# Every second pair of heads kept in the other half of the partitions: a hymba layer step on one NeuronCore

## The chip, the cores and the metric

One NeuronCore of a Trainium2 chip runs the whole program. The metric is the device time of one execution in microseconds (us), taken as the median of several executions. The engines are TensorE (PE, its weight loads shown apart as PEld), VectorE (DVE), ScalarE (ACT), GpSimd (POOL) and SyncE (SP, which issues most transfers).

## The reference, cut to what matters

One layer of a streaming encoder over 1024 prompt frames, 16 meta tokens and one chunk of 64 sample frames. After a norm and a projection, half of the columns feed an RWKV-7 head group: 8 heads of 64, each with a 64x64 state that is updated token by token.

```
def wkv_step(S, inp):
    r_t, w_t, k_t, v_t, a_t, b_t = inp
    sa = jnp.einsum('bhij,bhj->bhi', S, a_t)
    S = S * w_t[:, :, None, :] + sa[..., None] * b_t[:, :, None, :] + v_t[..., None] * k_t[:, :, None, :]
    return S, jnp.einsum('bhij,bhj->bhi', S, r_t)
...
    wh = heads(decay); S_fin, y = lax.scan(wkv_step, wkv0, (rh, wh, kh, vh, -kk, kk * ah))
```

The other half feeds a sliding-window attention group. Both outputs go through one output projection and a squared-ReLU MLP. All of it is float32.

## The kernel before

The program has three phases: the input projection; the heads (function `tile_heads`); then output projection and MLP. The change is in the heads alone. There the tokens are taken as NT = 9 tiles of 128, and a tile is two chunks of 64, `e` = 0 and 1, which lie in partitions 0 to 63 and 64 to 127 (`chunk[e]`). The 8 heads are four pairs `p`, a head being `2p + hp`. Within a chunk the recurrence is turned into matrices: a strictly triangular 64x64 matrix of each head and chunk (rows written by step `ab`, masked into `Ab[:, 0]`) is inverted, and the inverse, kept transposed in `XT`, is applied to the keys and to a product of values.

One pass of `step(j)` on PE does, in the order of the code (the line numbers are those of the profile):

- five levels of the inversion, `level_p` (L807, L814), `level_t` (L827), then `corner_p` (L837) and `corner_t` (L848). Each product goes to DVE (a mask at L1476, a transpose `Xs` at L1485, the copy `P5` at L1479) or ACT and comes back to PE. Other work of PE stands between the levels as filler: among it the transposes of values and of keys, `turn(j, "tr_v", ...)` and `turn(j, "tr_a", ...)` (L774), ahead of level 4.
- `solve` (L911), between the two corner steps: 16 products of 64x64, one for each head and chunk, of `Ak` with the values, into bank 2 (`z`). ACT copies it at L1275 into the right half of `AZ`; the left half holds the turned keys.
- `apply` (L923): 16 products of `XT` with `AZ`, 128 columns each, into banks 2 and 6 (`wu0`, `wu1`), which ACT copies into `WU` (L1280, two instructions).
- `turn_probs` (L882, L885), `read_inner` (L936, L940, L944), which needs `WU`, then `transfers` (L958 to L964), and near the end of the pass `pairs_b` (L791), which writes the triangles `ab` of the next tile, and the state steps (L973, L981).

Every PE instruction names a part of the array by its operands: the partitions that it reads choose the rows, the partitions that it writes choose the columns. A 64x64 product so takes a quarter, (rows, columns) in halves 0 and 1. In `solve` and `apply` both are `chunk[e]`, so that only the quarters (0,0) and (1,1) work; `pairs`, `read_inner` and `transfers` use all four. A float32 product that is no transpose stands in the trace as two records (MATMUL, with two LDWEIGHTS); a transpose stands as one.

PE runs its instructions in the order of the code. Eight banks of PSUM are shared; the table `SCHEDULE` says which step uses which bank, in turn, and `Fills` counts the fills, so that a step waits until the one ahead of it in its bank has been read. ACT and DVE also run in an order that is written out by hand. On ACT the order from the last corner on is: `corner` (L1229), `prep_exp` (L1169, L1172), `turned_hats` (L1203, L1205), `applied` (L1280). On DVE `products(j, 5)` (L1479) is followed by eleven steps up to `inner` (L1530), then `transfers` (L1537).

Of the kernel before, what the change touches and what calls it, by code (L numbers as in the profile page):

```python
# [9 lines left out]
ACT = mybir.ActivationFunctionType  # L10
AX_X = mybir.AxisListType.X

P = 128
# [498 lines left out]
class Setup:  # L512
# [93 lines left out]
    def tensor(self, pe):  # L606
# [8 lines left out]
        for p in range(4):  # L615
# [56 lines left out]
def tile_heads(nc, s, v, setup, outp, i, o):  # L672
# [38 lines left out]

    def attends(j, e):
        return j + e > 0
# [25 lines left out]
    with nc.Block() as block:  # L739
        @block.tensor  # L740
        def _(pe):
# [34 lines left out]

            def turn_hats(j):
                pe.wait_ge(bh_ok.sem, bh_ok.n(j))
                turn(j, "tr_b", bh[:])
                pe.wait_ge(kh_ok.sem, kh_ok.n(j))  # L780
                turn(j, "tr_k", kh[:])

            def pairs(j, part, lhs):

                for hp in range(2):
                    pe.wait_ge(f.read_of(f"{part}{hp}'"), f.before(f"{part}{hp}'", j - 1))
                for p in range(4):
                    for e in range(2):
                        for hp in range(2):
                            rows = chunk[hp]  # L790
                            mm = pe.matmul(both(out(f"{part}{hp}'")[chunk[e], P * p:P * p + P]), lhs[rows, p, chunk[e]],  # L791
                                           both(ARs[j % 2][rows, p])[:, :, chunk[e]], start=True, stop=True)
                            if p == 3 and e == 1:
                                mm.then_inc(full(f"{part}{hp}'"), 1)

            def heads(g):
                return enumerate(range(g, 8, 2))
# [106 lines left out]
            def solve(j):  # L904

                pe.wait_ge(f.read_of("ak1'"), f.nth("ak1'", j - 1))
                pe.wait_ge(f.read_of("tr_v"), f.nth("tr_v", j))
                pe.wait_ge(f.read_of("z"), f.before("z", j))
                for h in range(8):
                    for e in range(2):  # L910
                        mm = pe.matmul(out("z")[chunk[e], 64 * h:64 * h + 64], Ak[chunk[e], 0, h], vtok[chunk[e], 64 * h:64 * h + 64],  # L911
                                       start=True, stop=True)
                mm.then_inc(full("z"), 1)

            def apply(j):
                pe.wait_ge(f.read_of("tr_a"), f.nth("tr_a", j))
                pe.wait_ge(f.read_of("z"), f.nth("z", j))
                pe.wait_ge(f.read_of("t5"), f.nth("t5", j))
                for g in range(2):
                    pe.wait_ge(f.read_of(f"wu{g}"), f.before(f"wu{g}", j))  # L920
                    for n, h in heads(g):
                        for e in range(2):
                            mm = pe.matmul(out(f"wu{g}")[chunk[e], P * n:P * n + P], XT[chunk[e], h], AZ[chunk[e], h], start=True, stop=True)  # L923
                    mm.then_inc(full(f"wu{g}"), 1)
# [86 lines left out]
            def step(j):  # L1011
# [22 lines left out]
                turn(j, "tr_a", ARs[j % 2][:, :, 0:P])  # L1034
# [103 lines left out]
        def _(act):  # L1138
# [134 lines left out]
            def solved(j):  # L1273
                act.wait_ge(f.full_of("z"), f.nth("z", j))
                act.activation(AZ[:, :, 64:P], h4(out("z")[:]), ACT.Copy).then_inc(read("z"), 1)  # L1275

            def applied(j):
                for g in range(2):
                    act.wait_ge(f.full_of(f"wu{g}"), f.nth(f"wu{g}", j))
                    act.activation(WU[:, group[g]], q4(out(f"wu{g}")[:]), ACT.Copy).then_inc(read(f"wu{g}"), 1)  # L1280
# [1202 lines left out]
```

## Time and profile before

| what | value |
| --- | --- |
| three timed executions | 1514.18, 1515.6, 1516.73 us; median 1515.6 |
| the profiled execution | 1517.51 us, of which the span of the trace is 1515.7 |
| PE busy | 1454.9 us (96%), 15784 MATMUL records |
| DVE, ACT, POOL busy | 720.9, 555.6, 159.7 us |
| mean granted TensorE clock | 0.985 of full speed |
| the heads | about 310 to 605 us of the span |

Nine passes of the heads take 32 to 34 us each. PE shows as busy nearly always, but its records overlap and its ends are modelled: what counts below is when a step starts and what it waited for.

### The profile page before, as it was taken

How to read it: one execution, taken by the hardware profiler on the slowest of the kernel's cores; microseconds unless marked ns; L12 is line 12 of the kernel's file. 1: busy time of each engine (PE TensorE's matmuls, PEld its weight loads, DVE VectorE, ACT ScalarE, POOL GpSimd, SP SyncE). 2: the span in 40 equal slices, each digit the busy share in tenths (PEclk: the TensorE clock that was granted, in tenths of full speed). 3: DMA queues.
4: the chain of work that ended last, by engine and by line, in shares of the span. 5: the costliest groups of instructions: out<-in, count | busy, mean ns of one | idle time of the engine just before them, and what ended most of it. 6: DMA issues, size and time to landing. Idle time of an engine off the chain costs nothing.

```text
span 1515.7 us, 37142 instructions
## 1 busy us (share of the span) xinstructions
PE 1454.9 (96%) x15784; PEld 1386.0 (91%) x15784; DVE 720.9 (48%) x1216; ACT 555.6 (37%) x1105; POOL 159.7 (11%) x171
## 2 busy tenths in 40 slices
PE   6999999689999999899899999999999999999998
PEld 5999999568778887799899999999999999999998
DVE  6113333368777875334553335433354333543335
ACT  7442321236666755523432322223222232222321
POOL 3000000124333432311100000000000000000000
PEclk9999999889999999999999999999999999999999
DMA  7121110100000001321121011110111101111003
GB/s 194 38 52 42 42 42 28 28 10 4 4 4 5 4 18 41 96 84 43 56 71 41 28 55 55 41 42 28 55 55 39 44 28 55 55 36 47 28 0 119
DMA packets 82200, 66.58 MB, mean 44 GB/s; under 512 B 14625, under 2 KB 74187, under 8 KB 82091
## 3 DMA queue, kind: packets, MB, share of 16 engines
q1 hardware_dynamic: 80187, 64.39, 14.3%
q8 instruction: 90, 1.47, 0.4%
q10 hardware_dynamic: 1840, 0.53, 0.2%
q14 instruction: 19, 0.16, 0.0%
q0 software_dynamic: 64, 0.03, 0.0%
HBM read 59.55 MB, written 5.44 MB: 43 GB/s over the span
## 4 chain that ended last, share of the span: by engine, by line
PE 50%; DVE 0%; ACT 0%; issue 0%
PE bank L106 17%; PE bank L108 17%; PE bank L107 16%; PE bank L2385 1%; DVE xn L2094 0%; ACT upper L2101 0%; DVE proj L2313 0%; DVE a_low L2107 0%; PE bank L2072 0%; ACT proj L2082 0%; DVE hT L2302 0%; ACT proj L2084 0%; DVE r_low L2107 0%
## 5 line engine op out<-in xcount | busy, mean ns | idle before, releaser
L106 PE MATMUL bank<-upper,w_first 128*128 128x384 f32 (+1 forms) x840 | 276.8, 330 | 4.3 <-DVE a_low L2107 2.9
L108 PE MATMUL bank<-upper,w_first 128*128 128x384 f32 (+1 forms) x840 | 275.1, 328 | 0.0
L2302 DVE TENSOR_TENSOR hT<-hT,bank 128x384 f32<-128x384 f32 (+1 forms) x384 | 198.6, 531 | 122.2 <-PE bank L108 119.6
L106 PE MATMUL bank<-u_hi,dw_hi 128*128 128x384 f32 (+1 forms) x768 | 250.7, 326 | 0.0
L108 PE MATMUL bank<-u_hi,dw_lo 128*128 128x384 f32 (+1 forms) x768 | 250.4, 326 | 0.0
L107 PE MATMUL bank<-u_lo,dw_hi 128*128 128x384 f32 (+1 forms) x768 | 250.3, 326 | 0.0
L2295 DVE TENSOR_TENSOR u_lo<-xn,u_hi 128x320 fp32r<-128x320 f32 (+1 forms) x96 | 51.5, 537 | 295.5 <-ACT u_hi L2257 295.5
L106 PEld LDWEIGHTS bank<-upper,w_first 128*128 128x128 f32 x840 | 158.6, 189 | 5.6 <-DVE a_low L2107 3.2
L106 PE MATMUL bank<-x_hi,w_hi 128*128 128x384 f32 (+1 forms) x480 | 160.2, 334 | 0.0
L108 PEld LDWEIGHTS bank<-upper,w_first 128*128 128x128 f32 x840 | 158.5, 189 | 0.0
L107 PE MATMUL bank<-x_lo,w_hi 128*128 128x384 f32 (+1 forms) x480 | 158.4, 330 | 0.0
L108 PE MATMUL bank<-x_hi,w_lo 128*128 128x384 f32 (+1 forms) x480 | 158.2, 330 | 0.0
L106 PEld LDWEIGHTS bank<-u_hi,dw_hi 128*128 128x128 f32 x768 | 144.2, 188 | 0.0
L107 PEld LDWEIGHTS bank<-u_lo,dw_hi 128*128 128x128 f32 x768 | 144.2, 188 | 0.0
L108 PEld LDWEIGHTS bank<-u_hi,dw_lo 128*128 128x128 f32 x768 | 144.2, 188 | 0.0
L2239 ACT ACTIVATE dw_hi<-proj 128x1024 fp32r<-128x1024 f32 x32 | 32.2, 1054 | 303.6 <-PE bank L108 303.0
L107 PE MATMUL bank<-r_low,w_first 128*128 128x384 f32 (+1 forms) x420 | 137.8, 328 | 0.0
L107 PE MATMUL bank<-a_low,w_first 128*128 128x384 f32 (+1 forms) x420 | 137.2, 327 | 0.0
L2249 ACT ACTIVATE proj<-bank 128x320 f32<-128x320 f32 (+1 forms) x96 | 45.4, 473 | 212.1 <-PE bank L108 212.1
L244 ACT ACTIVATE proj<-bank 128x384 f32<-128x384 f32 (+3 forms) x60 | 28.6, 478 | 172.2 <-PE bank L108 172.1
L106 PEld LDWEIGHTS bank<-x_hi,w_hi 128*128 128x128 f32 x480 | 90.4, 188 | 0.9 <-DVE x_lo L336 0.2
L107 PEld LDWEIGHTS bank<-x_lo,w_hi 128*128 128x128 f32 x480 | 90.4, 188 | 0.7
(304 smaller groups left out, 2370.1 us busy)
## 6 DMA issues: line engine op xcount, KB each, us to landing
w_stage<-in_w_up SPq DMA_DIRECT2D x32, 512.0 KB, 4.5
proj<-in_w_down SPq DMA_DIRECT2D x32, 512.0 KB, 4.2
proj<-in_x SPq DMA_DIRECT2D x18, 512.0 KB, 5.4
w_stage<-in_w_in SPq DMA_DIRECT2D x16, 512.0 KB, 3.8
w_stage<-in_w_in SPq DMA_DIRECT2D x8, 256.0 KB, 4.5
out_y_prompt<-w_stage SPq DMA_DIRECT2D x4, 512.0 KB, 2.6
w_stage<-in_w_out SPq DMA_DIRECT2D x6, 256.0 KB, 2.9
w_stage<-in_w_out SPq DMA_DIRECT2D x12, 128.0 KB, 3.8
```

The source lines that it names most:

```text
L106: pe.matmul(out, hi, x_hi, start=first, stop=False)
L107: pe.matmul(out, hi, x_lo, start=False, stop=False)
L108: return pe.matmul(out, lo, x_hi, start=False, stop=last)
L244: act.activation(proj[:, bass.ds(u, 1), c:c + n].rearrange("p a n -> p (a n)") if not isinstance(u, int) else proj[:, u, c:c + n], bank[3 ...
L2239: act.activation(dw_hi[:, h], d_stage[:, h], ACT.Copy).then_inc(dwh.sem, 1)
L2249: act.activation(relu[:, e, 0:n], bank[k][:, 0:n], ACT.Relu).then_inc(up_read.sem, 1)
L2295: dve.tensor_tensor(u_lo[:, h, c:c + n], u32[:, e, 0:n], u_hi[:, h, c:c + n].bitcast(F32), ALU.subtract).then_inc(u_lo_ok.sem, 1)
L2302: dve.tensor_tensor(hT[:, m, c:c + n], hT[:, m, c:c + n], bank[dn_bank(b, j)][:, 0:n], ALU.add).then_inc(dn_add.sem, 1)
L2385: mm = pe.transpose(bank[y_bank(t) + m // 4][0:P - lo, P * (m % 4):P * (m % 4) + P], hT[:, m, P * t + lo:P * t + P], ident[:])
```

## The change

The triangles of the odd pairs (heads 2, 3, 6 and 7) are kept with their chunks swapped: chunk 0 in partitions 64 to 127 and chunk 1 in 0 to 63. For that

- `pairs` writes the odd pairs' triangle half of `ab` to the other half of the partitions; the half against the queries stays. One product of 128 columns becomes two of 64;
- `turn_keys` replaces the turn of the keys: for an odd pair, instead of one transpose, two products with the identity, each with one chunk's 64 columns as weights, that write to the other half;
- `solve` reads from `chunk[e]` and writes to `chunk[e ^ odd]`, into two banks (`z0` in bank 2, `z1` in bank 0), and its order alternates between even and odd pairs; ACT copies it in two instructions;
- `apply` reads from `chunk[e ^ odd]` and writes to `chunk[e]`, `wu0` now holding the even pairs and `wu1` the odd ones, again in alternation.

```diff
--- before.py
+++ after.py
@@ -620,7 +620,7 @@
 
 SCHEDULE = [("p1", 5), ("cen^", 3), ("t1", 6), ("pt1^", 1), ("pm1^", 4), ("p2", 5), ("s0a", 2), ("s0b", 7), ("vt", 0),
             ("t2", 6), ("o1^", 4), ("p3", 5), ("kk'", 1), ("asq", 1), ("t3", 6), ("tr_v", 2), ("tr_a", 7), ("p4", 5),
-            ("var^", 1), ("t4", 6), ("bon", 4), ("p5", 5), ("z", 2), ("t5", 6), ("tr_b", 7), ("tr_k", 1), ("s1a", 0), ("s1b", 5),
+            ("var^", 1), ("t4", 6), ("bon", 4), ("p5", 5), ("z0", 2), ("z1", 0), ("t5", 6), ("tr_b", 7), ("tr_k", 1), ("s1a", 0), ("s1b", 5),
             ("wu0", 2), ("wu1", 6), ("pt0", 4), ("pm0", 7), ("q0", 1), ("q1", 3), ("gate^", 5), ("tg0", 0), ("tg1", 2), ("o0", 6),
             ("ab0'", 7), ("ab1'", 4), ("st0", 0), ("ak0'", 6), ("ak1'", 5), ("y0", 1), ("zw''", 7), ("za''", 4), ("st1", 2), ("y1", 3)]
 
@@ -709,6 +709,10 @@
 
         return ap.rearrange("p (x t) -> p x t", x=2)
 
+    def of_pairs(tile, odd):
+
+        return tile[:].rearrange("p (a b c) d -> p b a c d", a=2, b=2)[:, odd]
+
     def attends(j, e):
         return j + e > 0
 
@@ -774,6 +778,18 @@
                     mm = pe.transpose(out(name)[:, P * p:P * p + P], src[:, p], ident[:])
                 mm.then_inc(full(name), 1)
 
+            def turn_keys(j):
+                pe.wait_ge(f.read_of("tr_a"), f.before("tr_a", j))
+                A = ARs[j % 2][:, :, 0:P]
+                for p in range(4):
+                    to = out("tr_a")[:, P * p:P * p + P]
+                    if p % 2:
+                        for e in range(2):
+                            mm = pe.matmul(to[chunk[1 - e]], A[:, p, chunk[e]], ident[:], start=True, stop=True)
+                    else:
+                        mm = pe.transpose(to, A[:, p], ident[:])
+                mm.then_inc(full("tr_a"), 1)
+
             def turn_hats(j):
                 pe.wait_ge(bh_ok.sem, bh_ok.n(j))
                 turn(j, "tr_b", bh[:])
@@ -788,13 +804,14 @@
                     for e in range(2):
                         for hp in range(2):
                             rows = chunk[hp]
-                            mm = pe.matmul(both(out(f"{part}{hp}'")[chunk[e], P * p:P * p + P]), lhs[rows, p, chunk[e]],
-                                           both(ARs[j % 2][rows, p])[:, :, chunk[e]], start=True, stop=True)
+                            to, keys, queries = out(f"{part}{hp}'"), lhs[rows, p, chunk[e]], both(ARs[j % 2][rows, p])[:, :, chunk[e]]
+                            if part == "ab" and p % 2:
+                                pe.matmul(to[chunk[1 - e], P * p:P * p + 64], keys, queries[:, 0], start=True, stop=True)
+                                mm = pe.matmul(to[chunk[e], P * p + 64:P * p + P], keys, queries[:, 1], start=True, stop=True)
+                            else:
+                                mm = pe.matmul(both(to[chunk[e], P * p:P * p + P]), keys, queries, start=True, stop=True)
                             if p == 3 and e == 1:
                                 mm.then_inc(full(f"{part}{hp}'"), 1)
-
-            def heads(g):
-                return enumerate(range(g, 8, 2))
 
             def level_p(j, l):
 
@@ -905,23 +922,31 @@
 
                 pe.wait_ge(f.read_of("ak1'"), f.nth("ak1'", j - 1))
                 pe.wait_ge(f.read_of("tr_v"), f.nth("tr_v", j))
-                pe.wait_ge(f.read_of("z"), f.before("z", j))
-                for h in range(8):
-                    for e in range(2):
-                        mm = pe.matmul(out("z")[chunk[e], 64 * h:64 * h + 64], Ak[chunk[e], 0, h], vtok[chunk[e], 64 * h:64 * h + 64],
-                                       start=True, stop=True)
-                mm.then_inc(full("z"), 1)
+                for odd in range(2):
+                    pe.wait_ge(f.read_of(f"z{odd}"), f.before(f"z{odd}", j))
+                for n in range(4):
+                    for odd in range(2):
+                        h = 4 * (n // 2) + 2 * odd + n % 2
+                        for e in range(2):
+                            mm = pe.matmul(out(f"z{odd}")[chunk[e ^ odd], 64 * n:64 * n + 64], Ak[chunk[e], 0, h],
+                                           vtok[chunk[e], 64 * h:64 * h + 64], start=True, stop=True)
+                        if n == 3:
+                            mm.then_inc(full(f"z{odd}"), 1)
 
             def apply(j):
                 pe.wait_ge(f.read_of("tr_a"), f.nth("tr_a", j))
-                pe.wait_ge(f.read_of("z"), f.nth("z", j))
+                for odd in range(2):
+                    pe.wait_ge(f.read_of(f"z{odd}"), f.nth(f"z{odd}", j))
+                    pe.wait_ge(f.read_of(f"wu{odd}"), f.before(f"wu{odd}", j))
                 pe.wait_ge(f.read_of("t5"), f.nth("t5", j))
-                for g in range(2):
-                    pe.wait_ge(f.read_of(f"wu{g}"), f.before(f"wu{g}", j))
-                    for n, h in heads(g):
+                for n in range(4):
+                    for odd in range(2):
+                        h = 4 * (n // 2) + 2 * odd + n % 2
                         for e in range(2):
-                            mm = pe.matmul(out(f"wu{g}")[chunk[e], P * n:P * n + P], XT[chunk[e], h], AZ[chunk[e], h], start=True, stop=True)
-                    mm.then_inc(full(f"wu{g}"), 1)
+                            mm = pe.matmul(out(f"wu{odd}")[chunk[e], P * n:P * n + P], XT[chunk[e ^ odd], h], AZ[chunk[e ^ odd], h],
+                                           start=True, stop=True)
+                        if n == 3:
+                            mm.then_inc(full(f"wu{odd}"), 1)
 
             def read_inner(j):
 
@@ -1031,7 +1056,7 @@
                     pe.sem_inc(full("asq"), 1)
                 level_t(j, 3)
                 turn(j, "tr_v", v_in(j))
-                turn(j, "tr_a", ARs[j % 2][:, :, 0:P])
+                turn_keys(j)
                 level_p(j, 4)
                 if not first:
                     out_var(j - 1, j)
@@ -1271,13 +1296,16 @@
                 act.activation(yq[:], yq[:], ACT.Exp, scale=-0.5).then_inc(yrs.sem, 1)
 
             def solved(j):
-                act.wait_ge(f.full_of("z"), f.nth("z", j))
-                act.activation(AZ[:, :, 64:P], h4(out("z")[:]), ACT.Copy).then_inc(read("z"), 1)
+                for odd in range(2):
+                    act.wait_ge(f.full_of(f"z{odd}"), f.nth(f"z{odd}", j))
+                    act.activation(of_pairs(AZ, odd)[:, :, :, 64:P], out(f"z{odd}")[:, 0:256].rearrange("p (a c d) -> p a c d", a=2, c=2),
+                                   ACT.Copy).then_inc(read(f"z{odd}"), 1)
 
             def applied(j):
-                for g in range(2):
-                    act.wait_ge(f.full_of(f"wu{g}"), f.nth(f"wu{g}", j))
-                    act.activation(WU[:, group[g]], q4(out(f"wu{g}")[:]), ACT.Copy).then_inc(read(f"wu{g}"), 1)
+                for odd in range(2):
+                    act.wait_ge(f.full_of(f"wu{odd}"), f.nth(f"wu{odd}", j))
+                    act.activation(of_pairs(WU, odd), out(f"wu{odd}")[:].rearrange("p (a c d) -> p a c d", a=2, c=2),
+                                   ACT.Copy).then_inc(read(f"wu{odd}"), 1)
 
             def y_out(j):
                 if j > 0:
```

On PE, the keys' turn and what follows it, in the pass of the second tile (`AR1` holds its keys and queries), before:

```order
L774 MATMUL bank2<-ident,proj 128x128 x4
L774 MATMUL bank7<-ident,AR1 128x128 x4
L814 MATMUL bank5<-Xs,Ad 64x32 x16
L994 MATMUL bank1<-yq,ones_bd 128x512
L827 MATMUL bank6<-XTs,Pm 32x32 x32
L768 MATMUL bank4<-RK,rk_bd 128x128 x4
L837 MATMUL bank5<-Xs,Ab 32x32 x16
L911 MATMUL bank2<-vtok,w_stage 64x64 x16
L848 MATMUL bank6<-XTs,P5 64x32 x16
```

and now (`w_stage` is the memory in which `Ak` lies):

```order
L778 MATMUL bank2<-ident,proj 128x128 x4
L790 MATMUL bank7<-ident,AR1 128x128
L788 MATMUL bank7<-ident,AR1 64x128 x2
L790 MATMUL bank7<-ident,AR1 128x128
L788 MATMUL bank7<-ident,AR1 64x128 x2
L831 MATMUL bank5<-Xs,Ad 64x32 x16
L1019 MATMUL bank1<-yq,ones_bd 128x512
L844 MATMUL bank6<-XTs,Pm 32x32 x32
L772 MATMUL bank4<-RK,rk_bd 128x128 x4
L854 MATMUL bank5<-Xs,Ab 32x32 x16
L931 MATMUL bank2<-vtok,w_stage 64x64 x2
L931 MATMUL bank0<-vtok,w_stage 64x64 x2
```

The four transposes of the keys have become two transposes and four products of half the width, in turn, and `solve` goes to two banks in turns of two; nothing else in this place has changed its order.

On PE, the pairs of the next tile, first eight products of `ab`, before:

```order
L791 MATMUL bank7<-AR1,Bt 64x128
L791 MATMUL bank4<-AR1,Bt 64x128
L791 MATMUL bank7<-AR1,Bt 64x128
L791 MATMUL bank4<-AR1,Bt 64x128
L791 MATMUL bank7<-AR1,Bt 64x128
L791 MATMUL bank4<-AR1,Bt 64x128
L791 MATMUL bank7<-AR1,Bt 64x128
L791 MATMUL bank4<-AR1,Bt 64x128
```

and now, the same two pairs:

```order
L812 MATMUL bank7<-AR1,Bt 64x128
L812 MATMUL bank4<-AR1,Bt 64x128
L812 MATMUL bank7<-AR1,Bt 64x128
L812 MATMUL bank4<-AR1,Bt 64x128
L809 MATMUL bank7<-AR1,Bt 64x64
L810 MATMUL bank7<-AR1,Bt 64x64
L809 MATMUL bank4<-AR1,Bt 64x64
L810 MATMUL bank4<-AR1,Bt 64x64
L809 MATMUL bank7<-AR1,Bt 64x64
L810 MATMUL bank7<-AR1,Bt 64x64
L809 MATMUL bank4<-AR1,Bt 64x64
L810 MATMUL bank4<-AR1,Bt 64x64
```

Each product of an odd pair is two now, one after the other from the same rows of the array into different columns.

## Rows read from the trace of the kernel before

**Rows 1.** Windows, eight passes: us; busy of PE, PEld, DVE, ACT, POOL; PEclk.

```profile
309.94:343.91 33.97, 28.93 (x924) 24.92 (x925) 20.67 (x39) 15.54 (x34) 8.33 (x9) 0.85 0.02 4
...
538.75:570.68 31.93, 31.00 (x974) 25.34 (x971) 25.30 (x49) 21.29 (x54) 12.84 (x14) 1.00 0.11 33
sum 260.74, PE 252.74 PEld 208.75 DVE 199.84 ACT 161.24 POOL 97.85; mean PE 31.59 PEld 26.09 DVE 24.98 ACT 20.16 POOL 12.23
```

**Rows 2.** Timeline of PE around the turn of the keys: start, us, tiles, count.

```profile
451.89 0.66 PE L774 MATMUL bank<-ident,proj 128*128 128x128 f32 x4
452.38 0.60 PE L774 MATMUL bank<-ident,AR 128*128 128x128 f32 x4
452.91 0.30 PE L814 MATMUL bank<-Xs,Ad 64*64 64x32 f32 x4
```

**Rows 3.** Timeline of all engines, the same pass: transposes of DVE and level 2.

```profile
444.38 0.45 DVE L1485 STREAM_TRANSPOSE Xs<-bank 128x256 f32<-128x256 f32 x1
...
445.02 1.01 PEld L814 LDWEIGHTS bank<-Xs,Ad 64*64 64x64 f32 x32 [0.20 <-DVE Xs L1485]
...
452.00 0.45 DVE L1485 STREAM_TRANSPOSE Xs<-bank 128x256 f32<-128x256 f32 x1 [0.72 <-PE bank L827]
...
457.53 0.42 DVE L1479 COPY P<-bank 128x256 f32<-128x256 f32 x1 [0.69 <-PE bank L837]
```

**Rows 4.** Timeline of PE from solve to read_inner.

```profile
457.41 1.15 PE L911 MATMUL bank<-vtok,w_stage 64*64 64x64 f32 x32
458.49 1.12 PE L848 MATMUL bank<-XTs,P 32*64 32x32 f32 x32
...
461.10 1.93 PE L923 MATMUL bank<-AZ,XT 64*64 64x128 f32 x32
462.96 0.66 PE L882 MATMUL bank<-ident,Pr 128*128 128x128 f32 x4
463.45 0.27 PE L885 MATMUL bank<-ident,Pq 128*64 128x128 f32 x1
463.72 0.34 PE L936 MATMUL bank<-Ab,WU 64*64 64x64 f32 x8
463.88 0.29 PE L940 MATMUL bank<-Ab,WU 64*64 64x64 f32 x8
464.00 0.30 PE L944 MATMUL bank<-w_stage,vtok 64*64 64x64 f32 x8
```

**Rows 5.** Timeline of PE after the heads: transposes, then products into half the columns.

```profile
620.38 0.50 PE L1999 MATMUL bank<-ident,proj 128*128 128x128 f32 x3
620.81 0.65 PE L899 MATMUL bank<-PT,vtk 128*64 128x256 f32 x4
```

**Rows 6.** Timeline of ACT, the same pass.

```profile
458.61 0.60 ACT L1275 ACTIVATE AZ<-bank 128x512 f32<-128x512 f32 x1 [1.25 <-PE bank L911]
459.65 0.39 ACT L1229 ACTIVATE XT<-bank 128x256 f32<-128x256 f32 x1 [0.45 <-PE bank L848]
...
462.57 1.09 ACT L1280 ACTIVATE WU<-bank 128x512 f32<-128x512 f32 x2
```

**Rows 7.** Windows, columns as in Rows 1: ACT from L1229 on; then read_inner to the next pass.

```profile
459.65:463.67 4.02, 4.02 (x61) 3.47 (x61) 3.84 (x9) 3.92 (x8) 3.60 (x4) 1.00 0.01 4
463.72:474.76 11.04, 10.94 (x358) 9.68 (x357) 9.22 (x17) 3.45 (x14) 6.16 (x7) 1.00 0.02 5
```

**Rows 8.** Instructions of L923 (apply), who waited for it: us, times.

```profile
  ACT WU L1280: 0.5, 2
```

**Rows 9.** Timeline of DVE, the same pass: transfers.

```profile
468.39 0.76 DVE L1537 TENSOR_TENSOR Tr<-bank,Tr 128x256 f32<-128x256 f32 x2 [0.98 <-PE bank L964]
```

**Rows 10.** Timeline of PE: attend's last products, then pairs_b.

```profile
468.80 0.54 PE L901 MATMUL bank<-PTm,vmt 64*64 64x128 f32 x5
...
469.18 0.28 PE L901 MATMUL bank<-PTm,vmt 64*64 64x128 f32 x2
469.23 0.98 PE L791 MATMUL bank<-AR,Bt 64*64 64x128 f32 x28
```

## The prediction

> **What bounds the kernel now.** I read the windows of single passes first, then the timeline of each engine through one pass, the one from 441.85 to 474.76 us, and last what a step waited for. A pass takes 31.93 us where nothing disturbs it; the eight passes whose start and end I know take 260.74 us, and the first of them ran at a mean clock of 0.85 [rows 1]. PE shows as busy throughout, so its share says nothing; what counts is who is waited for at three places.
>
> Around the turn of the keys PE itself is late. The last transpose of DVE that level 4 needs ends at 452.45, and PE follows such a result by 0.19 us (444.83 to 445.02), so level 4 could start at 452.64. It starts at 452.91, when PE is through with the eight transposes [rows 2, 3]. Work added there lands on the path whole.
>
> At the last corner two things come together. `solve` starts at 457.41 and the next step, L848, at 458.49, and that step also needs the copy of DVE that ends at 457.95 [rows 3, 4].
>
> From L848 to `read_inner` it is ACT that decides. ACT waits 0.45 us for L848, and from then on it is busy for 3.92 of 4.02 us, until its last copy of `WU`; `read_inner` starts 0.06 us later, at 463.72 [rows 4, 6, 7]. `apply` (461.10 to 462.96 [rows 4]) runs beside this chain: in all nine passes together ACT waited for it 0.5 us, in two of them [rows 8]. From `read_inner` to the next pass PE is busy for 10.94 of 11.04 us and never out of work, so a delay there is again a delay of everything [rows 7].
>
> **The turn of the keys: +0.64 us a pass.** Four transposes become two transposes and four products of 64 columns of weights, in turn. What does a change between these kinds cost? Within a kind, the 128-column records follow each other by 0.11 us ((0.60 - 0.27) / 3, with 0.27 as the length of one record); from the last transpose, which starts at 452.71, to the 64x64 products of L814 it is 0.20 [rows 2, 4]. The nearest row to the new pattern comes after the heads, transposes followed by products into half of the columns: the last transpose starts at 620.61, the product at 620.81, again 0.20 [rows 5]. Against that stands one place where nothing is lost: L885, with 64 columns of weights behind full transposes, starts 0.10 after the last of them [rows 4]. L885 is itself a transpose and writes from partition 0 on; the new products are of L899's kind, so I go by [rows 5]. After such a change the first record also takes some 0.05 us more: the first four transposes of [rows 2] take 0.66, the second four 0.60.
>
> The two products of a pair go to different column halves and run side by side, as L899 does: its four records of 256 columns take 0.65 us, where one after the other they would need four times 0.22 [rows 5]. They are two records each, so a pair takes 0.16, and 0.20 to the next kind. In sum from the first key transpose to level 4: 0.20 + (0.16 + 0.20) + (0.20 + 0.05) + (0.16 + 0.20) = 1.17, against 0.53 now [rows 2]: +0.64. The other bound, no loss at any of the changes, is 0.11 + 0.22 + 0.11 + 0.11 + 0.20 = 0.75, or +0.22.
>
> The Trainium skill, "TensorEngine Tiling (Array Packing)", section "Tiling Modes", says that a change of the tiling mode drains TensorE, while a change of the tile alone does not. By that rule the sum is the one with 0.20 at each change; the trace agrees with it in [rows 5] and not at L885 [rows 4].
>
> DVE moves back by the same 0.64, since its copy at L1479 waits for the corner behind it. That costs nothing more: before `transfers` DVE has 0.98 us of waiting for PE [rows 9].
>
> **Solve: -0.35.** Its 32 records run on two quarters. `read_inner`, with products of the same size on four, takes 0.12 us for 8 records (463.88 to 464.00) [rows 4]; 32 would take 0.48, half of the 0.96 that `solve` takes now, and L848 could start 0.48 earlier. But it cannot start ahead of the copy at L1479, which does not move against `solve`'s start: 457.95 + 0.19 = 458.14, and 458.49 - 458.14 = 0.35. I take 0.35; the bounds are 0 (below) and 0.48. ACT's copy becomes two instructions, perhaps 0.78 for 0.60 us (L1229 has half of the columns and takes 0.39). They lie in ACT's waits around L1275, 1.25 ahead and 0.45 behind [rows 6]; without that cover it would be 9 x 0.18 = 1.6 us in all. Bank 0, which `z1` now takes, is next wanted by the scores, behind L848 and eight transposes of PE; ACT has read it by then.
>
> **Apply: nothing.** At the four-quarter pace its 1.86 us become about 0.93. The start of `read_inner` is set by ACT, and ACT's chain begins with L848: it comes 0.35 earlier against the rest, whatever `apply` takes. What is late next is only PE itself, which stands idle for the 0.9 us saved. The 0.5 us of [rows 8] are the most that can come back; the first pass ran slow [rows 1] and pays more for its turn of the keys, up to 0.6. I set these two against each other.
>
> **Pairs: +0.06.** Eight of the 16 products of `ab` are split. 28 records of 128 columns take 0.98 - 0.27 = 0.71, or 0.026 each [rows 10]; at 0.015 for 64 columns the 16 records that become 32 take 0.48 instead of 0.42. The other bound is two quarters only, `solve`'s present 0.030: 0.96, +0.54. The order of the code goes through all four quarters, so I take the first.
>
> **Sum.** Nine passes of 0.64 - 0.35 = 0.29 are 2.6, eight `ab` of 0.06 are 0.5: +3.1 us. The profiled execution took 1517.5, so 1520.6 by its own time. It stands 1.9 over the median of the timed ones, 1515.6, and against that the forecast is 1518.7.
>
> **Rivals.**
> The first ends on the other side, not slower: **the changes of kind cost nothing**, as at L885. Then a pass has 0.22 - 0.35 + 0.06 = -0.07, in all -0.6, and the time is 1515.0. It decides if a change costs less than about 0.03 of the 0.15 (0.09 of draining, 0.05 for the first record) that I count three times a pass. The changes in [rows 2, 5] speak against it, L885 for it. Chance 0.17.
>
> **The split pairs lose their overlap.** Two products in a row now read the same rows of the array, where the code before changed rows at each product. If such neighbours wait for each other, `ab` takes +0.54 instead of +0.06, and 8 x 0.48 = 3.8 more: 1522.5. Against it: L901 has products that all read the same 64 partitions and write to alternating halves; its seventh record starts 0.38 us after the first (468.80 to 469.18), 0.063 each, where a quarter alone needs 0.11 [rows 10]. Chance 0.12. The Trainium skill, "TensorE: Matmul & The Clock Gate", section "Part 3: Packing small matmuls", lets a weight load overlap running products only when the row group differs. By that rule this rival would be the case; the rows of L901 do not agree with it.
>
> **The uneven waits go.** Eight passes at 31.93 would be 255.4, 5.3 less than they take; the first pass's clock accounts for 2.0, and 3.3 are pauses of PE that fall in some passes and not in others. If the new spacing of PE's work lost them all, 1515.4; alone that is no gain, and only together with the first rival does it come to less than 1512.6. Chance 0.12, and 0.04 that they grow by as much (1522).
>
> **The quarters don't help.** If `solve` keeps its pace, a pass costs 0.70 and all 1521.8. `read_inner` speaks against it. Chance 0.05.
>
> **How the numbers follow.** My forecast has 0.50, with its own range 1517.3 to 1520.2 from the 0.48 bound for `solve`, the 0.5 of [rows 8] and the first pass. About 0.2%, 3.0 us, is what a measurement can tell from no change, so the forecast lies right on that bound: a little over half of it counts as slower, together with the lost overlap, the idle quarters and longer pauses 0.46. The rest of it, the first rival and the lost pauses give 0.47 for no difference; faster by over 0.2% is the first rival with fewer pauses, 0.07. The range leaves out the far end of the lost overlap and the faster corner: 1514.7 to 1521.9.
>
> **What would show it.** Right: from the first key transpose to level 4 about 1.17 us instead of 0.53, with gaps of 0.20 at each change of kind; `solve` to L848 about 0.73 instead of 1.08, with the copy at L1479 as the last to arrive; `apply` half as long and, behind it, a wait of PE for `WU` of about 0.9 us a pass; undisturbed passes of about 32.3 us. Wrong: transposes and half products 0.11 apart; a start of `read_inner` that comes by more than 0.35 closer to `solve`; `ab` of 1.4 us and more.

## The result, and the profile after

| | median of six executions, us | range |
| --- | --- | --- |
| before, beside it | 1516.27 | 1514.18 to 1517.84 |
| after | 1523.47 | 1521.38 to 1526.78 |

The ratio is 1.0047, with an interval of 1.0033 to 1.0062: the change made the kernel slower by 7.2 us, where 3.1 were forecast, and 1523.5 lies above the range. The profiled execution took 1526.78 us, of which the span is 1525.0, at a mean clock of 0.981.

The windows of the eight passes (columns as in [rows 1]): the first, the second, the longest and the sum.

```profile
309.89:345.45 35.56, 28.47 (x946) 23.55 (x946) 21.24 (x40) 15.57 (x35) 8.19 (x9) 0.86 0.02 4
345.45:377.85 32.40, 31.25 (x1013) 25.22 (x1009) 25.03 (x48) 20.71 (x53) 12.53 (x14) 1.00 0.02 5
...
477.76:511.74 33.98, 32.06 (x1013) 25.64 (x1009) 25.54 (x49) 20.69 (x53) 12.87 (x14) 1.00 0.02 4
...
sum 267.82, PE 249.50 PEld 200.78 DVE 198.87 ACT 161.28 POOL 98.21; mean PE 31.19 PEld 25.10 DVE 24.86 ACT 20.16 POOL 12.28
```

The sum is 7.1 us above the 260.74 of before, but PE is busy for 3.2 us *less* in it. So PE does not work longer, it stands still longer, and passes of the same work differ by 1.6 us at a full clock.

PE around the turn of the keys, in the pass from 444.08 to 477.76 (start, us, tiles, count), against [rows 2]:

```profile
454.95 0.66 PE L778 MATMUL bank<-ident,proj 128*128 128x128 f32 x4
455.44 0.27 PE L790 MATMUL bank<-ident,AR 128*128 128x128 f32 x1
455.65 0.44 PE L788 MATMUL bank<-ident,AR 128*64 128x128 f32 x4
456.02 0.33 PE L790 MATMUL bank<-ident,AR 128*128 128x128 f32 x1
456.27 0.44 PE L788 MATMUL bank<-ident,AR 128*64 128x128 f32 x4
456.64 0.54 PE L831 MATMUL bank<-Xs,Ad 64*64 64x32 f32 x12
```

From the first key transpose to level 4 it is 1.20 us instead of 0.53. The first transpose is followed after 0.21, level 4 starts 0.20 after the last product began, and the second transpose takes 0.33 for 0.27: each change of kind costs what [rows 5] showed.

PE from `solve` to `read_inner` in the same pass, against [rows 4]:

```profile
461.15 0.69 PE L931 MATMUL bank<-vtok,w_stage 64*64 64x64 f32 x32
461.77 1.12 PE L865 MATMUL bank<-XTs,P 32*64 32x32 f32 x32
...
464.38 1.05 PE L946 MATMUL bank<-AZ,XT 64*64 64x128 f32 x32
465.37 0.66 PE L899 MATMUL bank<-ident,Pr 128*128 128x128 f32 x4
465.86 0.27 PE L902 MATMUL bank<-ident,Pq 128*64 128x128 f32 x1
466.99 0.34 PE L961 MATMUL bank<-Ab,WU 64*64 64x64 f32 x8 [0.85 <-ACT WU L1307]
```

`solve` (L931) takes 0.62 to the next step instead of 1.08, `apply` (L946) 0.99 instead of 1.86. But `read_inner` (L961) then waits for ACT's `WU`, and from L865 to `read_inner` it is 5.22 as before (5.23). Who was last at L865, `solve` or the copy of DVE ([rows 3])? All engines there:

```profile
461.26 0.42 DVE L1507 COPY P<-bank 128x256 f32<-128x256 f32 x1 [0.69 <-PE bank L854]
...
461.77 0.83 PEld L865 LDWEIGHTS bank<-XTs,P 32*64 32x64 f32 x26
461.77 0.94 PE L865 MATMUL bank<-XTs,P 32*64 32x32 f32 x26
461.88 0.66 ACT L1301 ACTIVATE AZ<-bank 128x256 f32<-128x256 f32 x2 [1.03 <-PE bank L931]
```

The copy ends at 461.68 and L865 starts 0.09 later. But the last product of `solve` (a record is 0.22 us long) began at 461.62, 0.15 ahead of L865, and before it was the same 0.15 (458.34 to 458.49 [rows 4]), though the copy had then been ready for 0.54 us. How soon PE can follow DVE shows in the kernel before, where PE stood idle for a result of DVE:

```profile
569.93 0.69 DVE L1468 STREAM_TRANSPOSE X<-XT 128x512 f32<-128x512 f32 x1
570.68 0.41 PEld L807 LDWEIGHTS bank<-X,Ab 32*32 32x32 f32 x38 [0.80 <-DVE X L1468]
```

That is 0.06 us. So the copy was ready in time, by some 0.03, and `solve` itself still set the start of L865. The two copies of `z` take ACT 0.66 us for 0.60 [rows 6], inside its waits.

What the sum did not have are rows like these, of PE's weight loads in two passes of the kernel after:

```profile
341.31 0.36 PEld L1006 LDWEIGHTS bank<-Qm,Ha 64*64 64x64 f32 x7
342.85 0.36 PEld L1006 LDWEIGHTS bank<-Qm,Ha 64*64 64x64 f32 x9 [1.19 <-issue]
...
444.08 0.59 PEld L824 LDWEIGHTS bank<-X,Ab 32*32 32x32 f32 x59
445.87 0.14 PEld L824 LDWEIGHTS bank<-X,Ab 32*32 32x32 f32 x5 [1.20 <-issue]
```

In the middle of a step whose operands are all there, PE stops for over a microsecond, and the profile names nothing that it waited for ("issue"). The kernel before has such pauses too:

```profile
337.13 0.23 PEld L964 LDWEIGHTS bank<-vtok,ktok 64*64 64x64 f32 x7
338.67 0.13 PEld L964 LDWEIGHTS bank<-vtok,ktok 64*64 64x64 f32 x1 [1.31 <-issue]
```

Where do they stand? I numbered PE's instructions in the order of the trace (weight loads, MATMULs and semaphore instructions each as one). This is my own count, of gaps over 0.2 us from the start of one weight load to the next within a step, eight of the nineteen in the kernel after:

```
resumes at   line    gap    number of the instruction
342.85       L1006   1.32   20 x 256 + 87
411.67       L824    0.73   37 x 256 + 86
445.87       L824    1.30   45 x 256 + 87
474.75       L812    0.49   52 x 256 + 87
508.52       L812    0.79   60 x 256 + 86
541.19       L812    0.43   68 x 256 + 87
575.02       L812    0.73   76 x 256 + 86
579.65       L824    1.44   77 x 256 + 86
```

They come at one number in every 256. A pass is 2009 such instructions before, 39 short of eight blocks, so that the boundaries wander by 39 from pass to pass; after, the 46 that the split products (of `ab` and of the keys' turn) and two more waits add make it 2055, seven over eight blocks, and the boundaries fall on the same steps in pass after pass. The page shows a queue for instructions (queue, packets, MB, share):

```profile
q8 instruction: 92, 1.51, 0.4%
```

These are packets of 16.4 KB. In the heads there are 68 of them, about one for each block, and PE resumed 2.2 to 2.9 us after the start of one in all nineteen pauses. Places without a pause agree: counted over the heads of all fourteen kernels below, wherever a read began between two of these numbers, PE passed the second one 2.1 us or more after the read had begun, whether it paused there or not.

### The profile page after: what moved, and what is told of

Read it like the earlier page. It is cut to its first block, busy times and chain, and to the rows that moved or that the text cites. A ratio compares the mean times of both kernels' runs of the same rounds, so it can differ in the third digit from the quotient of the medians.

```text
span 1525.0 us, 37565 instructions
## 1 busy us (share of the span) xinstructions
PE 1450.5 (95%) x15982; PEld 1375.1 (90%) x15982; DVE 719.5 (47%) x1216; ACT 555.6 (36%) x1114; POOL 159.6 (10%) x171
## 4 chain that ended last, share of the span: by engine, by line
PE 50%; DVE 0%; ACT 0%; issue 0%
PE bank L106 16%; PE bank L108 16%; PE bank L107 16%; PE bank L2413 1%; DVE xn L2122 0%; ACT upper L2129 0%; DVE proj L2341 0%; DVE a_low L2135 0%; PE bank L2100 0%; ACT proj L2110 0%; DVE hT L2330 0%; ACT proj L2112 0%; DVE r_low L2135 0%
```

## The experiments

The table gives the comparison and, from the profiled execution, three numbers of my own count: the time of passes 2 to 8 (start of the second to start of the ninth), the pauses in them (gaps as above, from 0.15 us on, less 0.02 each), and the rest for one pass. The first pass is left out, since its clock differs (0.85, 0.86); passes 2 to 8 ran at a granted clock of 1.00 in every kernel.

| kernel | median us | ratio to before | passes 2 to 8 | pauses | rest a pass |
| --- | --- | --- | --- | --- | --- |
| before | 1516.27 | | 226.8 | 5.0 | 31.68 |
| after | 1523.47 | 1.0047 [1.0033, 1.0062] | 232.3 | 8.9 | 31.91 |
| after_shift32 | 1523.56 | 1.0039 [1.0024, 1.0054] | 231.7 | 7.7 | 31.99 |
| after_shift192 | 1529.87 | 1.0072 [1.0059, 1.0086] | 228.8 | 5.4 | 31.93 |
| before_shift192 | 1529.39 | 1.0078 [1.0056, 1.01] | 226.2 | 4.4 | 31.69 |
| after_pad192 | 1514.67 | 1.0001 [0.999, 1.0013] | 227.6 | 3.9 | 31.96 |
| turn_only | 1521.67 | 1.0032 [1.0019, 1.0046] | 230.1 | 3.3 | 32.41 |
| split_only | 1517.11 | 1.0014 [1.0003, 1.0025] | 223.6 | 0.9 | 31.81 |
| turn_grouped | 1521.31 | 1.0043 [1.0028, 1.0057] | 227.9 | 6.1 | 31.68 |
| grouped_pad192 | 1514.67 | 0.999 [0.9979, 1.0] | 224.7 | 3.7 | 31.57 |
| act_cross | 1512.18 | 0.9988 [0.9978, 0.9998] | 220.0 | 1.7 | 31.19 |
| act_cross_pad128 | 1523.62 | 1.0046 [1.003, 1.0061] | 230.8 | 10.8 | 31.43 |
| apply_two_pad192 | 1517.69 | 1.0003 [0.999, 1.0015] | 225.2 | 1.6 | 31.94 |
| solve_two_pad192 | 1519.79 | 1.0021 [1.0009, 1.0034] | 228.9 | 3.3 | 32.23 |

The kernels before of the three groups, each on another chip, ran at 1517.12 (the shifts and turn_only), 1514.62 (after_pad192, turn_grouped, act_cross, split_only) and 1516.55 (grouped_pad192, act_cross_pad128, apply_two_pad192, solve_two_pad192), so ratios are compared, not medians.

Three limits of these columns. They come from one execution each, which lies up to 5 us from the median (grouped_pad192: 1509.69 against 1514.67). The ratio also holds what lies outside passes 2 to 8: from the start of the ninth pass to the end the executions take 940.1 to 947.9 us, with a clock of 0.83 to 1.00 in the first 40 us of that; so split_only can be 3.2 us shorter in passes 2 to 8 and still have a ratio of 1.0014. And the rest of a pass keeps the pauses that fall between two steps, which the count leaves out: the seventh pass of after_pad192 stops for 0.74 us at 532.45, at the same number of 256. The passes of act_cross and act_cross_pad128 are the same work and differ by 0.24 in it (31.19, 31.43). So differences under about 0.2 in the rest say little by themselves, and rows stand beside those that are used.

**Moving the blocks with waits.** My theory was that the place of the blocks makes the pauses; the rival, that the added work itself takes the time.

```diff
-            pe.wait_ge(s["wa_in"].sem, 32)
+            for _ in range(192):
+                pe.wait_ge(s["wa_in"].sem, 32)
             prep_z(0)
...
+            for _ in range(192):
+                pe.wait_ge(s["wa_in"].sem, 32)
             pairs_b(0)
```

All but the first of these waits are already met, and PE issues them ahead of the first pass. Two in a row become one instruction, so that the trace shows 95 and 94 of them, some 192 in all; in the kernel with 32 in place of 192 it shows 15 and 14, some 32 in all.

> The same with 32 extra instructions. Theory A: the pauses move to worse places, 2 to 4 us more of them, 1525 to 1527 us, ratio about 1.006 to 1.007. Rival B: 1523 us, as the changed kernel.

> The changed kernel with 192 extra instructions on TensorE ahead of the first pass (waits that are already met), in places where TensorE has 7 and 9 us of idle time. Nothing in the nine passes differs. Theory A (the loss beyond the working of the prediction is pauses of TensorE that stand at every 256th instruction of its stream, and the place of these in a pass decides how long they are): the pauses move to other places of each pass, and of the 12.2 us that they sum to in the changed kernel about 5 are left; time near 1516.5 us, ratio to before about 1.000. Rival B (the pauses belong to the denser work itself, where they stand in the program): same time as the changed kernel, about 1523 us, ratio 1.005, or up to 1 us more.

> The kernel before with the same 192 extra instructions ahead of the first pass. Its pass has 2009 instructions on TensorE, 39 less than 8 times 256, so the places of the pauses wander through the pass from pass to pass, and a shift of all of them should change little. Theory A: within 1.5 us of before, ratio 0.999 to 1.001. A rival by which the extra waits themselves cost or gain time would show it here.

With 192 the pauses in passes 2 to 8 fell from 8.9 to 5.4 us, as the theory has it, but the time rose: the first pass started at 321.80 instead of 309.89. The waits took PE about 20 us (0.11 for one instruction), and its idle time there hid only part of them. 32 of them moved it to 312.43 and left pauses and time about as they were, where I had expected worse. So the time of these runs decides nothing, and I had no rule good enough to say what a given shift does. The rest of a pass did not move, in either kernel (31.91, 31.93; 31.68, 31.69).

**Moving them with products.** 48 products of 32x32, 192 instructions, into a bank that is free, while PE waits for its first tile:

```diff
+            pe.wait_ge(f.read_of("ab0'"), f.before("ab0'", -1))
+            for _ in range(48):
+                pe.matmul(out("ab0'")[0:32, 0:32], ident[0:32, 0:32], ident[0:32, 0:32], start=True, stop=True)
```

> The changed kernel with 48 small dummy products (192 instructions of TensorE, about 1 us) ahead of the first pass, where TensorE waits 9 us anyway, in place of waits, which cost 12 us of start there. Nothing in the passes differs. Theory A (pauses at every 256th instruction, their length set by where they fall): the eight passes from the first start of level 1 to the ninth take 262 to 265 us instead of 267.8, and the time is 3 to 6 us under the changed kernel's, 1517.5 to 1520.5 us, ratio 1.001 to 1.003. Rival B (the loss belongs to the work where it stands): 267 to 268.5 us for the eight passes, ratio 1.0045 to 1.006.

The first pass started at 310.03, so these cost 0.1 us, and no pass has other work than after. The ratio went from 1.0047 to 1.0001, 7.0 us and more than I expected, and the pauses in passes 2 to 8 from 8.9 to 3.9: the place of the blocks alone is worth nearly as much as the whole measured difference of 7.2 us. The clock does not explain it: 0.86 and 0.85 in the first pass, 1.00 in passes 2 to 8 of both.

**The parts alone.** turn_only is the kernel before with four half products for two of its transposes, each to its own half; split_only splits the eight `ab` products and leaves them in their half.

```diff
-                turn(j, "tr_a", ARs[j % 2][:, :, 0:P])
+                turn_keys(j)
```

```diff
+                            if part == "ab" and p % 2:
+                                pe.matmul(to[chunk[e], P * p:P * p + 64], keys, queries[:, 0], start=True, stop=True)
+                                mm = pe.matmul(to[chunk[e], P * p + 64:P * p + P], keys, queries[:, 1], start=True, stop=True)
```

> The kernel before with only the turn of the keys changed: for odd pairs two products with the identity in place of a transpose, but written to their own half, so that all else is as before and the output is the reference's. By the working of the prediction 0.64 us a pass more from the first key transpose to level 4 (1.17 to 1.20 instead of 0.53), 9 x 0.64 = 5.8 us, plus or minus 2 for pauses that move: 1520 to 1524 us, ratio 1.0025 to 1.005. Rival (the change of kind is free or hidden): ratio 1.000 to 1.0015.

> The kernel before with only the odd pairs' products of ab split in two, each written to its own half, so that all else is as before. From the first to the last record of ab 0.06 us more by the prediction's working, or 0.5 if products that read the same rows in succession waited for each other. By the first 0.5 us in all, plus or minus 3 for pauses that move (2041 instructions a pass, 7 less than 8 times 256, so that they stay in place): ratio 0.9985 to 1.0025; by the second 4 us more, ratio 1.002 to 1.005.

The rest of a pass rose by 0.73 us with the turn (0.64 in the sum, 0.67 in the rows) and by 0.13 with the split (0.06 in the sum). 0.13 is also what the traces show from the first product of `ab` to the first state step, 0.94 us before and 1.07 after:

```profile
469.07 0.32 PE L791 MATMUL bank<-AR,Bt 64*64 64x128 f32 x1
...
470.01 0.22 PE L973 MATMUL bank<-Ha,Tr 64*64 64x64 f32 x1
```

```profile
472.12 0.32 PE L812 MATMUL bank<-AR,Bt 64*64 64x128 f32 x1
...
473.19 0.61 PE L998 MATMUL bank<-Ha,Tr 64*64 64x64 f32 x14
```

The split pairs did not lose their overlap, which would have been 0.54.

**The turn, grouped.** The order of the pairs is 0, 2, 1, 3, so that the kind changes twice instead of four times:

```diff
-                for p in range(4):
+                for p in (0, 2, 1, 3):
```

> The changed kernel with the turn of the keys in the order 0, 2, 1, 3: both transposes first, then the four half products, so that there is one change of kind ahead of level 4 instead of three. The number of instructions is the same, so the pauses keep their places. Theory (each change costs 0.15 us): from the first key transpose to level 4 about 0.89 us instead of 1.20, 9 x 0.3 = 2.7 us less, 1520 to 1521.5 us, ratio about 1.003. Rival (what costs is the products, not the changes): 1.2 us as before, ratio 1.0047.

> after with the 48 small products of after_pad192 and with the keys' pairs turned in the order 0, 2, 1, 3, so that the shape changes twice and not four times in a pass. Theory A (each change of shape costs 0.15 to 0.2 us on the path): from the first turn of the keys to level 4 0.89 us, not 1.20, and about 0.3 us less in each pass than after_pad192: eight passes 258 to 259.5 us, ratio 0.998 to 0.9995. Rival (level 4 waits for something else, or the pauses move again): eight passes within 0.8 us of the 261.2 of after_pad192 and ratio 1.000 or above.

In turn_grouped level 4 starts 0.90 after the first key transpose (417.94 to 418.84), as the theory has it, but the ratio stayed at 1.0043, where about 1.003 was expected. With the blocks moved, PE in one pass of grouped_pad192:

```profile
417.14 0.66 PE L778 MATMUL bank<-ident,proj 128*128 128x128 f32 x4
417.63 0.38 PE L790 MATMUL bank<-ident,AR 128*128 128x128 f32 x2
417.94 0.66 PE L788 MATMUL bank<-ident,AR 128*64 128x128 f32 x8
418.53 0.65 PE L831 MATMUL bank<-Xs,Ad 64*64 64x32 f32 x16
```

Level 4 starts 0.90 after the first key transpose instead of 1.20, and the rest of a pass is 0.39 less than in after_pad192. The ratios, 0.999 and 1.0001, have intervals that overlap; it is the rows that show the saving.

**The keys crossed by ACT.** PE transposes the four pairs as before, and ACT, which copies them anyway, writes the odd ones to the other half of the partitions in two instructions:

```diff
-                turn_keys(j)
+                turn(j, "tr_a", ARs[j % 2][:, :, 0:P])
...
+            def turned_odd(j):
+                for e in range(2):
+                    last = act.activation(of_pairs(AZ, 1)[chunk[1 - e], :, :, 0:64], keys(1)[chunk[e]], ACT.Copy)
+                last.then_inc(read("tr_a"), 1)
```

> The changed kernel, but the keys are turned by four transposes again, and the swap of the odd pairs' halves is left to ScalarE: it copies the even pairs as before and, after its copies of level 4, the odd pairs in two instructions that read one half of the partitions and write the other. The output is the reference's. Theory: the turn of the keys costs 0.53 us again, solve keeps its gain of 0.45, and ScalarE has idle time for the two copies, so a pass without pauses is 0.3 to 0.45 us shorter than before. With pauses of 5 to 12 us in all 1511 to 1519 us, ratio 0.997 to 1.002. Rival (ScalarE's extra copies delay its chain to read_inner): no gain over the changed kernel, ratio 1.004 or more.

ACT in one pass of act_cross, the second crossed copy and the copies of `z`:

```profile
485.82 0.38 ACT L1219 ACTIVATE AZ<-bank 64x256 f32<-64x256 f32 x1
486.39 0.66 ACT L1297 ACTIVATE AZ<-bank 128x256 f32<-128x256 f32 x2 [0.19 <-PE bank L919]
487.45 0.38 ACT L1250 ACTIVATE XT<-bank 128x256 f32<-128x256 f32 x1 [0.41 <-PE bank L853]
```

The crossed copies fill the wait ahead of `z` (1.03 us in after, 0.19 here). The rest of a pass is 31.19, 0.72 less than after, and with few pauses the ratio is the lowest of all, 0.9988, its interval just under 1. Then the same kernel with 32 of the small products (128 instructions) ahead of the first pass:

> act_cross with 32 small products (128 instructions of TensorE) ahead of the first pass, which come before anything that the passes wait for; nothing in a pass changes. Theory A (the pauses of TensorE stand at every 256th instruction of its stream, and their place in a pass decides their length): the same program with its blocks begun elsewhere falls into worse places; the eight passes rise from 254.5 us to 259 to 263, the pauses from 6.3 us by some 4 to 8, ratio to before 1.002 to 1.005. Rival (the gain of act_cross is only the work taken from TensorE, and the place of the blocks is no matter): the ratio stays at 0.998 to 0.9995 and the eight passes within 1 us of 254.5.

Windows of act_cross, the sixth pass and the sum:

```profile
470.53:501.83 31.30, 30.44 (x1006) 24.96 (x1002) 25.77 (x49) 21.15 (x55) 12.82 (x14) 1.00 0.02 4
...
sum 254.52, PE 240.97 PEld 197.93 DVE 200.81 ACT 164.29 POOL 97.53; mean PE 30.12 PEld 24.74 DVE 25.10 ACT 20.54 POOL 12.19
```

and of act_cross_pad128:

```profile
474.77:508.32 33.55, 31.21 (x1007) 25.31 (x1003) 25.90 (x49) 21.15 (x55) 12.85 (x14) 1.00 0.02 4
...
sum 263.91, PE 244.26 PEld 199.41 DVE 201.01 ACT 164.49 POOL 97.83; mean PE 30.53 PEld 24.93 DVE 25.13 ACT 20.56 POOL 12.23
```

The weight loads in that pass of act_cross_pad128 show one of its pauses:

```profile
477.88 0.43 PEld L819 LDWEIGHTS bank<-Xs,Ad 64*64 64x64 f32 x12 [0.20 <-DVE Xs L1513]
478.73 0.60 PEld L819 LDWEIGHTS bank<-Xs,Ad 64*64 64x64 f32 x18 [0.41 <-issue]
```

The passes have the same instructions and the eight take 9.4 us more; the ratio rises by 0.0058. That is more than I expected of it, and the rival (no matter where the blocks lie) is out.

**Two quarters again.** Each of `apply` and `solve` in after_pad192 with all even pairs first, then the odd ones:

```diff
-                for n in range(4):
-                    for odd in range(2):
+                for odd in range(2):
+                    for n in range(4):
```

> after_pad192 with apply in the old order, the even pairs' products first and then the odd pairs', so that it uses two quarters at a time again; the number of instructions is the same. Theory A (apply's saving lies behind ScalarE's copies of WU): apply takes 1.86 us again and not 0.98, the wait before the read of the inner part shrinks by the same, and the time stays: ratio 1.000 within 0.0015, eight passes within 1 us of 261.2. Rival (the four quarters pay in apply): 0.88 us more in each of 9 passes, 8 us, ratio 1.005 and eight passes 268.

PE in a pass of apply_two_pad192:

```profile
462.05 1.55 PE L946 MATMUL bank<-AZ,XT 64*64 64x128 f32 x32
463.53 0.66 PE L899 MATMUL bank<-ident,Pr 128*128 128x128 f32 x4
464.02 0.27 PE L902 MATMUL bank<-ident,Pq 128*64 128x128 f32 x1
464.65 0.35 PE L961 MATMUL bank<-Ab,WU 64*64 64x64 f32 x8 [0.36 <-ACT WU L1310]
```

`apply` takes 1.48 (not the 1.86 expected: products of the second half begin while the last of the first half still run), the wait before `read_inner` shrinks by the same 0.49 (0.85 to 0.36), and the rest of a pass stays (31.94, 31.96). The saving of `apply` is worth nothing here.

> after_pad192 with solve in the old order, two quarters at a time. Theory A (solve's saving is on the path): solve takes 1.08 us again and not 0.63, 0.35 to 0.455 us more in each of 9 passes, some 3 to 4 us: ratio 1.002 to 1.003, eight passes 264 to 265 us. Rival (ScalarE's copies of z start after the first half, so that the old order hides half of it): under 1.5 us, ratio 1.000 to 1.001.

PE in a pass of solve_two_pad192:

```profile
491.35 0.97 PE L931 MATMUL bank<-vtok,w_stage 64*64 64x64 f32 x32
492.25 1.12 PE L865 MATMUL bank<-XTs,P 32*64 32x32 f32 x32
```

`solve` takes 0.90 (again not the full 1.08), 0.28 more than in after, and the rest of a pass is 0.27 more. The saving of `solve` is on the path whole; the ratio rises by 0.002, as expected, though the two intervals just overlap.

## Why the prediction was wrong

The sign was right, and so was the path for the turn, `apply` and the pairs; the time was not, because one step was left standing on an assumption.

**The step that failed: "The uneven waits".** The prediction saw 3.3 us of pauses "that fall in some passes and not in others", took them over unchanged into its sum, and gave 0.04 to their growing by as much. What makes them was not asked, and the 3.3 was itself too small: the 31.93 us of a pass "where nothing disturbs it" held pauses already. With them counted out a pass before takes 31.68, and the pauses of passes 2 to 8 were 5.0. They stand at every 256th instruction of PE, so a change that adds 46 instructions to each pass must move them. In passes 2 to 8 they grew from 5.0 to 8.9 us, in the eight passes and the ninth together from 7.2 to 12.2, so by 5.0. Of the 7.2 us between the medians that is the larger part; after_pad192 shows that their place alone is worth 7.0.

**The turn of the keys: right.** +0.64 in the sum; 0.67 in the rows, 0.73 in turn_only. "TensorEngine Tiling (Array Packing)", section "Tiling Modes", of the Trainium skill has a change of mode drain TensorE; the trace agrees here, with 0.20 at each, and grouping the kinds took 0.30 of the 1.20 away; it does not at L902, which starts 0.10 behind a full transpose (465.76 to 465.86).

**Solve: the saving was right, its cap was wrong.** It was capped at -0.35 by the copy at L1479 and a delay of 0.19 behind it. The 0.19 was read behind a change of kind, where over passes 2 to 8 the gap behind the last transpose is always 0.20 and the delay behind DVE anything from 0.11 to 0.18; where PE stands idle for DVE the delay is 0.06. So the copy did not bind, L865 follows the last product of `solve` by 0.15 as before, and all of the four-quarter saving came, -0.46, near the bound of 0.48. `read_inner` came 0.47 closer to `solve` (6.31 to 5.84), more than the 0.35 that the prediction had named as a sign of being wrong.

**Apply: right.** Half as long, and the wait for `WU` (0.85) took it up. The prediction found that by asking what `read_inner` waits for, not how long `apply` takes.

**Pairs: right in kind, 0.07 too small** (+0.13 for +0.06). The rival of the lost overlap is out: with two products in a row from the same rows, the split cost 0.13 and not 0.54. "TensorE: Matmul & The Clock Gate", section "Part 3: Packing small matmuls", of the Trainium skill lets a weight load overlap running products only when the row group differs, and by that sentence the loss would have come; the trace does not agree, with its 0.13.

**The sum.** 0.67 - 0.46 + 0.13 = 0.34 a pass, 0.35 forecast. That they agree so well is luck: the errors of +0.03, -0.11 and +0.07 cancel. The rest of a pass without its pauses shows 0.23 to 0.31 (31.91 to 31.99 against 31.68), or 2.1 to 2.8 us in nine passes. The 0.03 to 0.1 a pass between the two I did not trace; it is of the size of the pauses between steps that the count leaves out. The other rivals (changes of kind free, quarters that don't help) are out by the same rows.

What stays open: that PE waits for the reading of its next block is argued from the reads on the instruction queue and from the 2.1 us, not shown, since no run changed the reads themselves. And the length of a pause at a given place could not be forecast: three of the shifts were misjudged, in sign (32 waits) and in size (the 192 and the 128 instructions of products, both larger than expected).

## What to carry to other kernels

Before a small change to a long unrolled program is costed, look for stops that the profile puts down to "issue" in the middle of a step, and count instructions between them; if the count is constant, any change in the number of instructions moves them, and two kernels are compared by a pass without its stops, or with the blocks put at several places. Between full transposes and products into half the columns a change costs 0.20 us here against 0.11 within a kind, so group the kinds, or let an engine that already copies the data move it to other partitions. A saving counts from the next wait on: `apply` became 0.87 us shorter and gave nothing; of `solve`'s 0.46, putting 0.28 back cost 0.27.

## What the hardware showed that was not expected

PE paused at one number in every 256 of its instructions, for up to 1.79 us (after_shift192, at 381.62), in every kernel here, and it resumed 2.2 to 3.2 us after a 16.4 KB read on the instruction queue began. 128 or 192 small instructions ahead of the loop, with no other edit, moved the ratio of the whole program by 0.0058 up or 0.0046 down. 384 waits that were already met, some 192 instructions of 0.11 us, put the first pass off by 12 us (321.80 against 309.89), while 48 products with as many instructions, within PE's idle time, put it off by 0.1 (310.03).
